# PEER layer: u blocks as hi and lo parts from the first one, queries and scores in turns, 64 candidate sums, picking steps of even length

**Profiler page.** The page is one execution under the profiler, slowest core; times in us unless marked ns, Lnnn a source line. Parts: engine busy times, 40 slices in busy tenths (PEclk is TensorE's granted clock), DMA queues, the critical chain, the costliest instruction groups (busy, mean ns, idle before and its releaser), DMA issues.

```text
span 2242.0 us, 35611 instructions
## 1 busy us (share of the span) xinstructions
PE 2064.2 (92%) x12991; PEld 1824.0 (81%) x12991; DVE 1452.5 (65%) x2199; ACT 1006.0 (45%) x1964; POOL 290.8 (13%) x237
## 2 busy tenths in 40 slices
PE   6998899987999999969999879999999999999996
PEld 6876788877788888968888768877899998777775
DVE  5536677777767663244444552999899986666665
ACT  4443434357654443323332332111687765555554
POOL 2101000001000000030000000000566772000000
PEclk9999999998999999979999989999999999999998
DMA  7552566643547863310000172444444445555553
GB/s 255 188 188 85 179 235 222 229 159 141 186 173 243 281 225 113 94 58 1 1 1 1 54 164 78 138 132 133 144 140 141 142 151 197 187 188 190 192 188 131
DMA packets 212845, 333.58 MB, mean 149 GB/s; under 512 B 23654, under 2 KB 141148, under 8 KB 212584
## 3 DMA queue, kind: packets, MB, share of 16 engines
q1 hardware_dynamic: 209320, 321.20, 43.8%
q0 software_dynamic: 3392, 10.52, 1.3%
HBM read 330.58 MB, written 1.08 MB: 148 GB/s over the span
## 4 chain that ended last, share of the span: by engine, by line
PE 68%; DVE 15%; PEld 7%; ACT 3%; issue 3%; DMA 2%; SPq 1%; PEldq 1%; POOL 0%; DVEq 0%; ACTq 0%
PE psum L2213 18%; PE psum L2215 17%; PE psum L2214 17%; PE psum L2776 3%; PEld psum L2213 2%; PEld psum L2214 2%; PEld psum L2215 2%; PE psum L2625 2%; PE psum L2631 2%; DVE weights_lo L1532 2%; DVE u_turned_more L2131 1%; DVE u_turned L2131 1%; PE psum L2606 1%; DVE top_at L2065 1%; ACT weights_hi L1064 1%
## 5 line engine op out<-in xcount | busy, mean ns | idle before, releaser
L1532 DVE TENSOR_TENSOR weights_lo<-weights,weights_hi 128x1024 fp32r<-128x1024 f32 (+2 forms) x336 | 345.3, 1085 | 260.3 <-ACT weights_hi L1064 255.5
L2213 PE MATMUL psum<-input_hi,weights_hi 128*128 128x256 f32 x1288 | 372.0, 289 | 19.1 <-DVE weights_lo L1532 6.1
L1064 ACT ACTIVATE weights_hi<-weights 128x1024 fp32r<-128x1024 f32 (+2 forms) x336 | 289.3, 931 | 177.7 <-PEq L2260 118.7
L2214 PE MATMUL psum<-input_lo,weights_hi 128*128 128x256 f32 x1288 | 368.3, 286 | 0.0
L2215 PE MATMUL psum<-input_hi,weights_lo 128*128 128x256 f32 x1288 | 368.0, 286 | 0.0
L2213 PEld LDWEIGHTS psum<-input_hi,weights_hi 128*128 128x128 f32 x1288 | 251.1, 195 | 34.6 <-issue 32.8
L2214 PEld LDWEIGHTS psum<-input_lo,weights_hi 128*128 128x128 f32 x1288 | 251.2, 195 | 0.0
L2215 PEld LDWEIGHTS psum<-input_hi,weights_lo 128*128 128x128 f32 x1288 | 251.0, 195 | 0.0
L1043 POOL TENSOR_TENSOR u_lo<-u_turned,u_hi 128x512 fp32r<-128x512 f32 x158 | 208.2, 1339 | 295.3 <-ACT u_hi L1447 294.3
L2213 PE MATMUL psum<-v_hi,act_hi 128*128 128x512 f32 x512 | 203.7, 398 | 0.0
L2215 PE MATMUL psum<-v_hi,act_lo 128*128 128x512 f32 x512 | 200.2, 391 | 0.0
(11 more groups left out here) (380 smaller groups left out, 4290.2 us busy)
## 6 DMA issues: line engine op xcount, KB each, us to landing
u_rows<-in_peer_u_dram SPq DMA_DIRECT2D x512, 128.0 KB, 2.6
weights<-in_ffn_w_in_dram SPq DMA_DIRECT2D x44, 1024.0 KB, 7.6
v_rows_even<-in_peer_v_dram SPq DMA_DIRECT2D x64, 512.0 KB, 3.4
v_rows_odd<-in_peer_v_dram SPq DMA_DIRECT2D x64, 512.0 KB, 3.5
weights<-in_ret_w_in_dram SPq DMA_DIRECT2D x24, 1024.0 KB, 7.4
ada_rows_in<-in_ada_w_dram SPq DMA_DIRECT2D x24, 1024.0 KB, 5.3
weights<-in_ffn_w_out_dram SPq DMA_DIRECT2D x44, 512.0 KB, 6.4
weights<-in_lru_w_in_dram SPq DMA_DIRECT2D x12, 1024.0 KB, 6.2
```

Of the source, the lines that this page charges most:

```text
L1064: nc.scalar.activation(whi[:, r, at_], wraw[:, r, at_], ACT.Copy).then_inc(s_whi[r], 1)
L1532: ins = nc.vector.tensor_tensor(wlo[:, r, at_], wraw[:, r, at_], whi[:, r, at_].bitcast(F32), ALU.subtract)
L2213: nc.tensor.matmul(o, ah, bh, start=start, stop=False)
L2214: nc.tensor.matmul(o, ah, bl, start=False, stop=False)
```

**Starting point.**

| what | value |
| --- | --- |
| time, median of 3 runs | 2250.16 us (2249.72 to 2252.24) |
| profiled execution, its own time | 2243.81 us, span 2242.0 us |
| first block of u transposed, start | 1388.55 us |
| VectorE busy in 1400 to 1450, 1450 to 1500 and 1500 to 1550 us | 47.90, 48.20, 47.83 us of 50 |
| TensorE busy in the same | 48.32, 45.60, 48.03 us of 50 |
| VectorE busy in 1700 to 1750 us, with 27 u_lo instructions (two a block) | 50.00 us of 50 |
| VectorE busy in 1850 to 1900 us | 31.37 us of 50 |
| VectorE busy in 1360 to 1370 and 1370 to 1380 us | 0.00 and 0.00 us of 10 |
| granted TensorE clock in 1400 to 1850 us | 0.97 to 1.00 |

**Reference program.**

```python
def peer_ffn(h, q_w, sub_keys, u_tab, v_tab):
    t = h.reshape(-1, D_MODEL)
    n = t.shape[0]
    q = (t @ q_w).reshape(n, PEER_H, 2, PEER_DQ // 2)
    s = jnp.einsum('thpd,hpnd->thpn', q.astype(f32), sub_keys.astype(f32))
    s1, i1 = lax.top_k(s[:, :, 0], PEER_TOPK)
    s2, i2 = lax.top_k(s[:, :, 1], PEER_TOPK)
    cand_s = (s1[..., :, None] + s2[..., None, :]).reshape(n, PEER_H, PEER_TOPK * PEER_TOPK)
    cand_i = (i1[..., :, None] * PEER_NKEYS + i2[..., None, :]).reshape(n, PEER_H, PEER_TOPK * PEER_TOPK)
    top_s, pos = lax.top_k(cand_s, PEER_TOPK)
    idx = jnp.take_along_axis(cand_i, pos, axis=-1)
    gates = jax.nn.softmax(top_s, axis=-1).astype(h.dtype)

    def chunk(args):
        x_c, i_c, g_c = args
        act = jax.nn.gelu(jnp.einsum('chkd,cd->chk', u_tab[i_c], x_c))
        return jnp.einsum('chk,chkd->cd', g_c * act, v_tab[i_c])
    ...
```

**Change tried.** All 128 blocks of u are split into hi and lo parts; the plain product and its copy of the input are gone. The transposed block has four buffers, and VectorE transposes three blocks ahead (AHEAD). Queries and scores are issued in turns, and the keys 0 to 7 of both token tiles are searched before the loop. The remaining picking is cut into smaller items, spread over 55 steps by an assumed cost. Only 64 of the 256 pair sums are formed and searched; row and column of a pick are worked out by arithmetic. The last gated add and the norm ahead of the queries go token tile by token tile, and the first split of the query weights goes ahead of them.

```diff
+PEER_UNITS = [("q", 0), ("q", 1), *[("k", n) for n in range(4)], ("q", 2), ("s", 0), ("s", 1), ("q", 3),
+              ("q", 4), ("s", 2), ("s", 3), ("q", 5), ("q", 6), ("s", 4), ("s", 5), ("q", 7), ("s", 6), ("s", 7)]
...
 def peer_picks():
     for tt in range(TT):
-        yield from [("keys", tt, g) for g in range(0, 16, 2)]
-        yield from [("sums", tt, 0)] + [("picks", tt, h) for h in range(8)]
-        yield from [("places", tt, 0)] + [("match", tt, n) for n in range(4)] + [("gate", tt, 0)]
+        yield from [("keys", tt, g, 1.55) for g in range(8, 16)]
+        yield from [("sums", tt, 0, 1.5)] + [("picks", tt, h, 1.4) for h in range(8)]
+        yield from [("places", tt, 0, 3.9)] + [("match", tt, n, 1.9) for n in range(8)] + [("gate", tt, 0, 0.8)]
+SUMS = [(0, 1, 16, 0), (1, 4, 8, 16), (4, 8, 4, 40), (8, 16, 1, 56)]
+PICK_STEPS = 55
+def pick_steps():
+    todo, done = [[] for _ in range(PICK_STEPS)], 0.0
+    whole = sum(cost for *_, cost in peer_picks())
+    for what, tt, n, cost in peer_picks():
+        todo[int(PICK_STEPS * done / whole)].append((what, tt, n))
+        done += cost
+    return todo
+AHEAD = 3
 GROUPS = S // 4
-GROUP_FIRST = len(PICKS) + 3
-PARTED = GROUP_FIRST
+GROUP_FIRST = PICK_STEPS + 4
...
 # GpSimd
-            for j in range(PARTED, P):
-                b = j % 2
+            for j in range(P):
+                b, turned = j % 2, UT[j % 4]
                 for x in range(2):
                     half = slice(x * (KT // 2), (x + 1) * (KT // 2))
-                    pool.wait_ge(s_uh[b], 2 * parted(j) - 1 + x)
-                    nc.gpsimd.tensor_tensor(UTL[:, b, half, :], UT[:, b, half, :], UTH[:, b, half, :].bitcast(F32),
+                    pool.wait_ge(s_uh[b], 2 * parts_made(j) - 1 + x)
+                    nc.gpsimd.tensor_tensor(UTL[:, b, half, :], turned[:, half, :], UTH[:, b, half, :].bitcast(F32),
                                             ALU.subtract).then_inc(s_ul[b], 1)
...
 # VectorE, ahead of the queries
-            gated_add(5)
-            dve.wait_ge(s_x, 10)
-            modulate(X, GAIN[1], True)
+            split_lo(SLOTS["peer_q"])
+            gate, shift = row(), row()
...
+            gated(0)
+            scaled(0)
+            gated(1)
+            shifted(0)
+            scaled(1)
+            shifted(1)
...
-            split_lo(SLOTS["peer_q"])
-            for j in range(3):
-                split_lo(SLOTS["peer_q"] + j + 1)
+            split_lo(SLOTS["peer_q"] + 1)
+            split_lo(SLOTS["peer_q"] + 2)
...
 # VectorE, picking
                 elif what == "picks":
-                    top16(1, CV[:, n:n + 1, :], CX[:, n:n + 1, :], lambda h: CAND[:, n].rearrange("p a b -> p (a b)"))
+                    top16(1, CV[:, n:n + 1, :], CX[:, n:n + 1, :], lambda h: CAND[:, n])
                 elif what == "places":
-                    chain.done(nc.vector.tensor_scalar(CXH[:, 0], CX[:, :, :], 4, None, ALU.logical_shift_right))
-                    chain.done(nc.vector.tensor_scalar(CXH[:, 1], CX[:, :, :], 15, None, ALU.bitwise_and))
-                    chain.done(nc.vector.tensor_copy(CF[:, :, :, :], CXH[:, :, :, :]))
+                    nc.vector.tensor_scalar(CXH[:, 0], CX[:, :, :], 3, None, ALU.logical_shift_right)
+                    nc.vector.tensor_copy(at_, CX[:, :, :])
+                    chain.done(nc.vector.tensor_scalar(CXH[:, 1], CX[:, :, :], 2, None, ALU.logical_shift_right))
+                    chain.done(nc.vector.tensor_copy(CP[:, 0:2], CXH[:, :, :, :]))
+                    chain.done(nc.vector.tensor_scalar(x, x, 1.0, 0.0, ALU.subtract, ALU.max))
+                    chain.done(stt(x, y, 6.0, x, ALU.subtract, ALU.max))
+                    chain.done(stt(a, at_, 48.0, x, ALU.subtract, ALU.max))
+                    stt(b, a, -16.0, at_, ALU.mult, ALU.add)
+                    stt(y, a, -8.0, at_, ALU.mult, ALU.add)
+                    chain.done(stt(z, a, -4.0, at_, ALU.mult, ALU.add))
+                    chain.done(stt(b, y, 8.0, b, ALU.subtract, ALU.max))
+                    chain.done(stt(b, z, 24.0, b, ALU.subtract, ALU.max))
+                    chain.done(nc.vector.tensor_scalar(b, b, 0.0, None, ALU.max))
...
+            first_keys(0, 0)
+            split_lo(SLOTS["peer_q"] + 3)
+            first_keys(0, 1)
+            first_keys(1, 0)
+            for j in range(AHEAD):
+                turn_u(j)
+            first_keys(1, 1)
...
 # TensorE
+            for q in range(3):
+                queries(2 * q + 2)
+                scores(2 * q)
+                scores(2 * q + 1)
+                queries(2 * q + 3)
+            scores(6)
+            scores(7)
             def activations(j):
                 b = j % 2
                 if j >= 2:
                     pe.wait_ge(s_ag, j - 1)
-                if j < PARTED:
-                    pe.wait_ge(s_ut[b], j // 2 + 1)
-                    for k in range(KT):
-                        ins = nc.tensor.matmul(PS[:, 2 + b, 0:S], UF[plain_buffer(j)][:, k, :], HT[:, k, :],
-                                               start=k == 0, stop=k == KT - 1)
-                else:
-                    for k in range(KT):
-                        ...
+                for k in range(KT):
+                    if k % 4 == 0:
+                        pe.wait_ge(s_ul[b], 2 * parts_made(j) - 1 + k // 4)
+                    ins = mm3(PS[:, 2 + b, 0:S], UTH[:, b, k, :], UTL[:, b, k, :], HH[:, k, :], HL[:, k, :],
+                              k == 0, k == KT - 1)
```

More of the change, by code:

```diff
@@ L340, in na_unit, with peer_unit, parts_made @@
     return UNITS["rwkv"] + RW_UNIT[None, None, what, i]
+def peer_unit(kind, n):
+    return UNITS["peer"] + PEER_UNITS.index((kind, n))
 def peer_picks():
     for tt in range(TT):
-        yield from [("keys", tt, g) for g in range(0, 16, 2)]
-        yield from [("sums", tt, 0)] + [("picks", tt, h) for h in range(8)]
-        yield from [("places", tt, 0)] + [("match", tt, n) for n in range(4)] + [("gate", tt, 0)]
-PICKS = list(peer_picks())
-GROUPS = S // 4
-GROUP_FIRST = len(PICKS) + 3
-PARTED = GROUP_FIRST
[L359 to L366, removed]
+        yield from [("keys", tt, g, 1.55) for g in range(8, 16)]
+        yield from [("sums", tt, 0, 1.5)] + [("picks", tt, h, 1.4) for h in range(8)]
+        yield from [("places", tt, 0, 3.9)] + [("match", tt, n, 1.9) for n in range(8)] + [("gate", tt, 0, 0.8)]
+SUMS = [(0, 1, 16, 0), (1, 4, 8, 16), (4, 8, 4, 40), (8, 16, 1, 56)]
+assert all(first <= a < last and b < count for a in range(16) for b in range(16) if (a + 1) * (b + 1) <= 16
+           for first, last, count, _ in SUMS if first <= a < last)
+PICK_STEPS = 55
[6 more added lines that the diff above has]
+    return todo
+PICKS = pick_steps()
+PLACED = [j for j in range(PICK_STEPS) for what, *_ in PICKS[j] if what == "places"]
+PICKED = [j for j in range(PICK_STEPS) for what, *_ in PICKS[j] if what == "gate"]
+AHEAD = 3
+GROUPS = S // 4
+GROUP_FIRST = PICK_STEPS + 4
+assert all(p + 4 <= g for p, g in zip(PLACED, PICKED)) and PICKED[-1] + 5 <= GROUP_FIRST
+def parts_made(j):
+    return j // 2 + 1
 def slot_loads(s0, use):
@@ L532, in first_and_second_block @@
         WA = again.take("decay_and_a", [P, 4, 2, 2, 256])
+        NP = Region("k, before", again.at, 8 * KB).take("scaled", [P, TT, D])
         KD = again.take("rw_k", [P, 4, 512])
@@ L582, in first_and_second_block @@
                 stage.take("peer_scores1", [P, 16, P])]
[L583 to L586, removed]
+        CAND = stage.take("peer_sums", [P, 8, 64])
+        TV = stage.take("top_values", [P, TT, 16, 16])
+        TX = stage.take("top_at", [P, TT, 16, 16], U32)
+        TF = stage.take("top_at_f", [P, TT, 16, 16])
         CV = stage.take("pick_values", [P, 8, 16])
@@ L590, in first_and_second_block @@
         CF = stage.take("pick_at_f", [P, 2, 8, 16])
+        CP = stage.take("pick_places", [P, 4, 8, 16])
         PK = stage.take("picks", [P, 3, 8, 16])
@@ L610, in first_and_second_block @@
         IOTA = prow
-        GE = low.take("gates", [P, 2, 4, P])
+        UT = [Region("idle rows", rows_at + 4 * KB * n, 4 * KB).take(f"u_turned{j}", [P, KT, P])
+              for j, n in enumerate((0, 2, 1))] + [low.take("u_turned3", [P, KT, P])]
         GB = low.take("gelu_beside", [P, 2, S])
@@ L887, in _ @@
             sp.dma_start(KN[:, :, :], A["peer_sub_keys_2"][0].rearrange("h p n d -> n (h p) d")).then_inc(s_keys, 16)
-            for j in (2, 3):
-                r, use = slot(SLOTS["peer_q"] + j)
-                sp.wait_ge(s_wused[r], use + 1)
             sp.dma_start(IOTA[:, :], cols("iota")).then_inc(s_iota, 16)
+            r, use = slot(SLOTS["peer_q"] + 2)
+            sp.wait_ge(s_wlo[r], use + 1)
             u_tab, v_tab = A["peer_u_2"][0], A["peer_v_2"][0]
@@ L1027, in _ @@
             load_rows(14, 18)
[L1028 to L1036, removed]
[L1038 to L1039 removed]
+            r, use = slot(SLOTS["peer_q"] + 3)
+            pool.wait_ge(s_wlo[r], use + 1)
```

(121 more changed lines are left out.)

112 lines of the change are left out of this document (46 added, 66 removed).

**After the run.** Run time stayed within half a per cent, down by 0.25%.

| what | before | after |
| --- | --- | --- |
| median | 2252.11 us (2249.08 to 2252.61, 8 runs) | 2244.64 us (2241.82 to 2247.05, 8 runs) |
| ratio to before | | 0.9975, 95% interval 0.9965 to 0.9985 |
| profiled execution, own time (span) | 2243.81 us (2242.0) | 2244.17 us (2242.4) |

The account below looks back on a forecast made before the run. VectorE was taken to bound the first 49 blocks and TensorE the last 15. The loop falls from 476 to 439 us, about 7 us go ahead of it: -44, with 3 us allowed for stalls, gives 2209 us, range 2194 to 2228.

Parts of the forecast that it names:

- The first stretch: Loop over u, first 59 blocks: VectorE and TensorE nearly level, 3.1 us a block taken, 183 us in all.
- VectorE's time per block in the first 59 blocks: Loop over u: about 91 us of picking in 55 steps, with the 1.24 us transposition 2.9 us a block.
- The allowance for u rows: Loop over u: 3 us allowed for stalls on u rows, whose loads have less time per block.
- TensorE's price: Loop over u: three products of parts, 12.02 us for four blocks' worth, so 3.00 us a block.
- That the parts save time in the first stretch: Loop over u: all blocks run as three products of parts, TensorE needing 3.00 us a block.
- That VectorE was the limit of the first 49 blocks before: Loop over u, kernel before: VectorE busy 47.9 of 50 us, a block taking 3.90 us.
- The query stage: Ahead of the loop: splits of 4.54 us leave the queries' path, the tail shrinks a little; about 7 us gained.
- The 64 group blocks: Loop blocks with a gate group: they stay at 237 us, plus 3 us for longer gate products.
- The end of the loop: Blocks behind the last group: 5 remain, taking 16 us; forecast change of this stretch -32 us.
- The prediction's named way to a slower kernel: First 59 blocks: searches slow GpSimd towards 2.28 us, 4.2 us or more a block, 250 us, kernel near 2268; slower 0.04.

**Why the prediction was wrong.**

The prediction had the direction right and the size wrong: 2209 us forecast, 2244.64 measured. The kernel gained 7.5 us where 41 were expected. The loop over the u blocks has a first stretch (49 blocks before, 59 after), 64 blocks with a gate group each, and a few blocks behind them. The first stretch was to take 183 us and took 211.0.

**The main cause is VectorE's time per block in the first 59 blocks, beside GpSimd.** The prediction priced VectorE's picking, the search for the best keys and pairs, from rows of the kernel before, where GpSimd had next to nothing to do in this stretch, and came to 2.9 us a block. That step failed: VectorE's work alone took 3.09 us a block (182.6 us over 59). With parts made from block 0, GpSimd subtracts through the whole stretch (163.5 us busy of 211). VectorE's operations with two inputs in SBUF, the on-chip memory, then take longer. The match multiplication of 512 elements took 692 ns without GpSimd's work and 1303 ns on average with it (median 1668), the comparison 650 and 923 ns, a pair sum of 128 elements 290 and 838 ns. An integer shift of 128 elements with one input went from 184 to 788 ns too. With GpSimd's subtractions left out for the first 59 blocks, and TensorE's work kept (the hi part once more in place of the lo part), VectorE's busy time fell from 182.6 to 161.5 us, the stretch from 211.0 to 195.6, and the kernel from 2244.64 to 2229.33 us. The Trainium skill, "SBUF — State Buffer", section "SBUF: two separate sides", says that VectorE and GpSimd share a pair of ports which one of them holds for a whole instruction, among others where a VectorE operation has two inputs in SBUF, and the other stands still. The trace agrees: the multiplication took 0.69 us where it began in a pause of GpSimd and 1.67 us beside its row of subtractions, while the transposition, with one input, kept 1.24 us.

**The allowance for u rows was mis-sized, 3 us against a wait of 18.6 us.** The rows of a block come in by DMA, and each of two row buffers is loaded only after its own transposition. Where a picking step is short, VectorE is ready before the rows are. With the loads of blocks 2 to 55 left out the stretch took 203.5 us. With GpSimd's subtractions left out as well it took 176.6 us, 2.99 us a block. So TensorE's price, 3.00 us, held once both disturbances were gone; VectorE's 2.9 us was then more than its 2.69 us (158.4 us over 59), and the 183 us were even too much. The two interact: 15.4 us for the subtractions and 7.5 us for the loads alone, 34.4 together. Whichever is taken away first, the subtractions are worth more (15.4 or 26.9 us, against 7.5 or 19.0).

**That the parts save time in the first stretch failed as a step.** TensorE's product of parts is cheaper, 3.0 us a block against 3.55 us measured with the plain product. But with the plain product put back alone the kernel took 2242.20 us, not more than the 2244.64 of the whole change. The intervals of the two ratios to before, 0.9953 to 0.9976 and 0.9965 to 0.9985, overlap. The parts from block 0 gave nothing here, since they put GpSimd's work beside VectorE's two-input operations: with the parts but without the subtractions the first stretch took 195.6 us, with the plain product 209.3, with all of it 211.0.

**That VectorE was the limit of the first 49 blocks before was right, but TensorE stood close behind.** The last two blocks of the plain product, in the chain of waits of the kernel before:

```profile
1574.65 6.92 PE psum L2734 x32
```

That is 3.46 us of the 3.90 a block, so relief for VectorE alone could give no more than 0.44 us a block there.

**The query stage: forecast -7 us, measured +7.8 us.** This stage lies between the mixer's last transposes and the first u product. The forecast had the split of the first query weights leave its path. It did, 4.6 us: it ran while the row loads were awaited. But the new code waits for the shift row ahead of the first gated add, which starts about 8 us later than before, counted from the mixer's transposes. And the key transposes moved ahead of six of the eight queries, to a time when their load, queued behind the last query weights, had not landed: TensorE waits 7.3 us. With the shift row waited for at its use and the keys loaded one place earlier, the first u product came 15.2 us sooner, 7.4 us sooner than in the kernel before, and the kernel took 2232.63 us. So the 7 us of the forecast were there, under two waits of twice their size. The prediction looked only at what left the path, and not at what the new order waits for.

**What held.** The 64 group blocks kept their 238 us. The end of the loop, 15 blocks shortened to 5, gave 28.9 us where 32 were forecast. This is where the kernel's net gain comes from: ten blocks that stood behind the last group now run in the first stretch, which grew by only 14.8 us. The prediction's named way to a slower kernel had GpSimd slowed beside the searches, to 2.28 us a subtraction and 4.2 us or more a block. The subtractions of the first stretch took 1364 ns on average and 1841 ns at most, where their median in the kernel before was 1305 ns; the slowing that cost was VectorE's. (The time given for that way, 2268 us, does not follow from its own terms: 250 us in place of 183 is 67 us over 2209, that is 2276 us.)

**What to carry to other kernels.**

A duration from a row holds for the neighbours it had in that trace. Where a change gives GpSimd work beside VectorE's two-input operations, price these again; here they took 1.4 times (comparison, 923 ns against 650) to 3.5 times as long (a pair sum of 64 elements, 758 against 218), and a saving on TensorE was spent on it. When an order is changed, list for each new place what it now waits for, the loads above all: a row asked for two steps early and a load one place too late in its queue cost 15 us together.

**What the runs showed of the hardware.**

The one-hot stretch shows the same slowing, in both kernels. A comparison of 1024 elements took 1182 ns while GpSimd was idle, and the one-hot rows, a comparison of the same size, 1910 ns on average in 1660 to 1760 us of the changed kernel, beside the subtractions (the kernel before has the same mean there):

```profile
L2251 DVE TENSOR_TENSOR one_hots<-param_rows,picks_t 128x1024 f32<-128x1024 f32 x27 | 51.6, 1910 | 0.0
```

From the difference, 0.73 us, I estimate 47 us over 64 groups, of VectorE's time in a stretch where VectorE is busy 234.8 of 237.5 us. What of it the kernel could win was not tried.

The second surprise lies 290 us ahead of the change. The windows of the kernel before, in the token mixer (window, its length, busy us and instructions of PE, PEld, DVE, ACT, POOL, then granted clock, DMA share, GB/s):

```profile
985.00:990.00 5.00, 5.00 (x25) 5.00 (x25) 4.46 (x6) 2.33 (x3) 0.00 (x0) 0.50 0.00 0
990.00:995.00 5.00, 5.00 (x16) 3.90 (x15) 4.85 (x5) 1.07 (x3) 0.00 (x0) 0.52 0.00 0
995.00:1000.00 5.00, 1.28 (x6) 0.96 (x6) 4.79 (x11) 0.97 (x3) 0.00 (x0) 0.82 0.00 0
...
1005.00:1010.00 5.00, 4.87 (x38) 4.17 (x37) 2.29 (x5) 2.08 (x6) 0.00 (x0) 1.00 0.01 3
```

And those of the changed kernel:

```profile
985.00:990.00 5.00, 4.20 (x33) 4.23 (x33) 4.46 (x6) 3.25 (x5) 0.00 (x0) 0.87 0.00 0
990.00:995.00 5.00, 3.74 (x9) 2.48 (x9) 4.83 (x6) 2.22 (x6) 0.00 (x0) 0.50 0.00 0
995.00:1000.00 5.00, 0.01 (x1) 0.04 (x1) 4.90 (x7) 0.00 (x0) 0.00 (x0) 0.50 0.00 0
...
1005.00:1010.00 5.00, 5.00 (x14) 2.84 (x14) 1.07 (x3) 0.77 (x2) 0.00 (x0) 0.50 0.00 0
```

In the profiled execution of before, TensorE was busy at the lower level (0.50, which is 1.2 GHz) from 985 to 995 us, and the granted clock was 0.82 and 0.84 in the next two windows and 1.00 (2.4 GHz) in 1005 to 1010 us; it fell to 0.69 in 1010 to 1015 us. In that of the changed kernel the clock was 0.87 in 985 to 990 us, TensorE stood idle from 995 to 1000 us, and it had 0.50 from 990 until 1020 us. Why the one rose there and the other did not is left open. The same 16 multiplications took 2.02 us in the one and 3.75 us in the other, and the changed kernel's trace is 7.3 us behind by 1017 us and 8.0 us at the mixer's last transposes. The traces of five further kernels, each the changed kernel with an edit in the PEER layer only, show 0.50 or 0.51 in 1000 to 1020 us as well. The profiled execution of before, 2243.81 us, lies 6.4 us under the median of its first three runs, so I take it that this kernel's usual run has the lower level there too; no trace shows it. Without a comparison stretch by stretch, the two spans of 2242 us would have told that the change did nothing.
